# The experts' first product with 128-wide instead of 64-wide weight blocks

### What is the reference?

```python
def expert_choice_ffn(h, router_w, w1, w3, w2):
    ...
    gate, idx = lax.top_k(aff.T, cap)
    xe = xf[idx]
    hid = jax.nn.silu(jnp.einsum('ecd,edf->ecf', xe, w1)) * jnp.einsum('ecd,edf->ecf', xe, w3)
    ye = jnp.einsum('ecf,efd->ecd', hid, w2) * gate[..., None].astype(h.dtype)
    out = jnp.zeros_like(xf).at[idx.reshape(-1)].add(ye.reshape(-1, D).astype(xf.dtype))
    return out.reshape(B, T, D)
```

### What was edited?

The inner loop over the two 64-feature halves of a block now has one step of 128 features, for `w1` and for `w3`. Each matmul takes 128 weight columns and writes all 128 PSUM partitions of the block; there are half as many. Sums, order over `k`, semaphores, loads and everything else are the same.

```diff
                         for k in range(KD):
                             rhs = xeT[:, k // 4, CAP * (k % 4):CAP * (k % 4) + CAP]
-                            for c in range(0, P, 64):
-                                last = pe.matmul(lin_of(j, f)[c:c + 64, :], w[:, k, f * P + c:f * P + c + 64], rhs,
+                            n = P
+                            for c in range(0, P, n):
+                                last = pe.matmul(lin_of(j, f)[c:c + n, :], w[:, k, f * P + c:f * P + c + n], rhs,
                                                  start=(k == 0), stop=(k == KD - 1))
```

### Where does the old version spend its time?

How to read it: one execution, slowest core, us unless ns; L and a number is a source line. 1 busy time by engine, 2 the same in 40 slices (tenths; PEclk the granted TensorE clock), 3 DMA queues, 4 the chain that set the end, 5 groups by cost and what they waited for, 6 DMA issues and landing times.

```text
span 1813.6 us, 40314 instructions
## 1 busy us (share of the span) xinstructions
PE 1588.8 (88%) x17797; PEld 1051.5 (58%) x17797; DVE 680.9 (38%) x1411; ACT 437.5 (24%) x742; POOL 253.6 (14%) x263
## 2 busy tenths in 40 slices
PE   5999989999798789899999999888889959877976
PEld 2554436645366567666655477566665546665755
DVE  4534676722711111113149465554461342111112
ACT  3145315510311111113011254523220320000100
POOL 0000000000111111000000044355430011112111
PEclk9999999999899999898999999999899979888988
DMA  9534434052899999934211100011117159999981
GB/s 349 183 134 159 155 118 99 1 232 100 333 307 358 369 343 353 339 74 156 91 49 50 47 1 1 2 49 65 58 40 319 54 192 354 328 334 359 335 283 23
DMA packets 89967, 326.27 MB, mean 180 GB/s; under 512 B 11556, under 2 KB 17304, under 8 KB 81592
## 3 DMA queue, kind: packets, MB, share of 16 engines
q1 hardware_dynamic: 75824, 284.80, 42.8%
q0 software_dynamic: 9648, 32.65, 6.7%
q10 hardware_dynamic: 4312, 6.03, 0.9%
HBM read 301.30 MB, written 22.16 MB: 178 GB/s over the span
## 4 chain that ended last, share of the span: by engine, by line
PE 69%; DVE 7%; issue 7%; ACT 1%; DMA 1%; POOL 0%; POOLq 0%; ACTq 0%; DVEq 0%
PE pairs L225 18%; PE pairs L1611 17%; PE pairs L1623 6%; PE pairs L1628 3%; PE pairs L1594 2%; PE pairs L1251 2%; PE pairs L358 1%; PE pairs L2154 1%; PE pairs L2134 1%; PE pairs L1265 1%; PE pairs L2360 1%; PE pairs L2117 1%; PE pairs L2371 1%; PE pairs L749 1%; DVE arena L1535 1%
## 5 line engine op out<-in xcount | busy, mean ns | idle before, releaser
L225 PE MATMUL pairs<-hT,ring 128*128 128x128 f32 (+1 forms) x1120 | 306.0, 435 | 2.2 <-ACT hT L372 2.2
L1611 PE MATMUL pairs<-arena 128*64 128x80 f32 x5632 | 228.5, 247 | 77.0 <-issue 76.0
L1611 PEld LDWEIGHTS pairs<-arena 128*64 128x64 f32 x5632 | 221.5, 149 | 89.7 <-issue 89.6
L225 PEld LDWEIGHTS pairs<-hT,ring 128*128 128x128 f32 x1120 | 170.3, 192 | 138.5 <-issue 138.4
L372 ACT ACTIVATE arena<-pairs 128x512 f32<-128x512 f32 (+6 forms) x214 | 124.6, 598 | 390.4 <-PE pairs L225 126.4
L225 PE MATMUL pairs<-ring,hT 128*128 128x512 f32 (+1 forms) x448 | 178.4, 557 | 0.0
L1685 DVE TENSOR_TENSOR arena<-arena,pairs 128x160 f32<-128x160 f32 x64 | 20.6, 321 | 350.1 <-PE pairs L1611 350.1
L225 PEld LDWEIGHTS pairs<-ring,hT 128*128 128x128 f32 x448 | 84.4, 190 | 90.1 <-issue 87.1
L1611 PE MATMUL pairs<-arena,ring 128*64 128x80 f32 x2560 | 93.2, 233 | 8.3 <-issue 8.2
L1611 PEld LDWEIGHTS pairs<-arena,ring 128*64 128x64 f32 x2560 | 90.4, 137 | 13.8 <-issue 13.8
L1623 PE MATMUL pairs<-arena 128*64 128x512 f32 x352 | 83.1, 599 | 0.5 <-issue 0.3
(11 more groups left out here) (402 smaller groups left out, 2253.3 us busy)
## 6 DMA issues: line engine op xcount, KB each, us to landing
arena<-in_exp_w SPq DMA_DIRECT2D x66, 2048.0 KB, 12.0
ring<-in_exp_w SPq DMA_DIRECT2D x30, 2048.0 KB, 16.5
ring<-in_w_mod SPq DMA_DIRECT2D x24, 2048.0 KB, 8.3
ring<-in_w_in_ab SPq DMA_DIRECT2D x5, 2048.0 KB, 13.2
ring<-in_w_in_cd SPq DMA_DIRECT2D x5, 2048.0 KB, 8.4
ring<-in_w_out SPq DMA_DIRECT2D x4, 2048.0 KB, 11.0
h_rows<-arena POOLq DMA_DIRECT2D x10, 512.0 KB, 3.5
arena<-moe_rows ACTq DMA_DIRECT2D x4, 640.0 KB, 6.6
```

The lines of the kernel that those rows point to most:

```text
L225: last = pe.matmul(out, lhs(k), rhs(k), start=(k == 0), stop=(k == KD - 1))
L1611: last = pe.matmul(lin_of(j, f)[c:c + 64, :], w[:, k, f * P + c:f * P + c + 64], rhs, start=(k == 0), stop=(k == KD - 1))
```

### How fast was the old version?

| | |
|---|---|
| median of 3 runs | 1811.71 us (1809.51 to 1817.16) |
| the profiled execution's own time | 1815.41 us |
| its span in the profile | 1813.6 us, 40314 instructions |
| PE (TensorE matmuls) | 1588.8 us busy, 88% |
| PEld (weight loads, beside PE) | 1051.5 us busy, 58% |
| DVE / ACT / POOL | 38% / 24% / 14% |
| mean granted TensorE clock | 0.945 |
| moved by DMA | 326.27 MB, mean 180 GB/s |
| chain that ended last: PE pairs L1611 | 17% of the span |

### What was expected?

TensorE was taken to set the pace in the expert stages, through the first product's full-width loads. From 1812 us, +157 for loads, -45 for stalls and -20 for clock and weight waits gave 1904 us, range 1845 to 1960.

### Did it help?

Slower: a run takes 4.2% more time than it did.

| | before | with 128-wide blocks |
|---|---|---|
| median | 1810.61 us (1808.6 to 1817.16, 4 runs) | 1887.25 us (1886.31 to 1890.11, 4 runs) |
| span of the profiled execution | 1813.6 us | 1888.3 us |
| instructions | 40314 | 32122 |
| PE busy | 1588.8 us, 88% | 1749.0 us, 93% |
| PEld busy | 1051.5 us, 58% | 1215.7 us, 64% |

The kernel became slower: ratio 1.0419, 95% interval 1.039 to 1.0449.

A forecast was written before the change was run, and what follows sets the result against it.

The forecast's parts named there:

- a load of 109 ns against 71 ns for the pair, 157 us: In the experts' first product, a full-width record takes 109 ns against 71 ns for two halves: +157 us.
- about 40 of 85 us of stalls remain: In the expert loop, fewer instructions and slower TensorE hide more instruction fetching; 5 us stays in eight repeated rounds: -45 us.
- 20 us from fewer clock drops and less waiting on weights: Fewer stalls should also mean fewer clock drops and less waiting on weight transfers: -20 us.
- The way to the other side: In the first product, full-width loads hide behind 80 streaming columns and only stalls go: about 1760 us; chance of faster 0.09.

### Why was the prediction right?

Main cause, stated outright: with 128-wide blocks each record waits for its load of 128 weight columns, and such loads follow one another every 112 ns. In the kernel before the two 64-wide halves of a block ran side by side, and the same work took 70.3 ns a pair. An undisturbed expert went from 15.53 to 20.75 us, 32 x 5.22 = 167 us over both layers. Stalls of TensorE that no other engine caused ("issue" in the page, 84.2 us ahead of the first product) and a slow clock (31.5 us), 116 us together, were lost before the change and vanished with it.

**Which of load, streaming and number of records sets the pace.** At full clock a 128-wide record follows the last one by 111 to 112 ns, whether 80 columns move (after the change), 40 (with the moving columns split in two and the weights loaded for each part) or one (in another stage of the kernel before). So the price is that of the load. It isn't fixed for every record: with the halves one after the other, 64-wide records in the same half followed one another every 69 to 70 ns, where the load alone took 55 ns and the 80 moving columns are worth 67 ns by the pace of 512-column records (an estimate). Two halves strictly in sequence would thus take 139 ns; alternating they took 70.3, so the second half ran beside the first at almost no cost. Before the change a load hid behind the moving columns of its half; after it, the load is the longer of the two. The Trainium skill, "TensorE: Matmul & The Clock Gate", section "LDWEIGHTS (loading the stationary operand)", puts a load at its columns divided by 1.2 GHz, which gives as estimates 106.7 ns for 128 and 53.3 ns for 64; the 112 and 55 ns of the traces agree to 5%, at full clock, while at a granted clock of 0.50 a load of 128 took twice that, 213 to 216 ns. The Trainium skill, "TensorEngine Tiling (Array Packing)", section "Key Properties", says that different tiles can load and multiply in parallel; the 70.3 ns of the alternating pair, against 139 ns for the two in sequence, bear it out here.

**The step "a load of 109 ns against 71 ns for the pair, 157 us".** Right in kind and nearly in size. The price came from matmuls with one moving column at half clock (213 ns at a granted clock of 0.51, taken to full clock); the same matmuls at full clock, earlier in that trace, show 111 to 112 ns. Measured were 112.9 and 70.3 ns as means of a product, and 167 us for whole experts.

**The step "about 40 of 85 us of stalls remain".** Mis-sized. It took for granted that a jump back to the loop's start always costs a fetch of 5 us. All of the 84.2 us went: in the loop's later rounds no 16 KB instruction transfer was left (158 in the program before, 74 after). With only one of the two matrices full-width there were 78 transfers and no stalls either, at a faster pace than after the change; with the halves in sequence, which is as slow as the change but has all the old records, there were 158 transfers and 41.9 us of stalls, and with the moving columns split, slower still, 158 transfers and 27.0 us. A slower TensorE thus hides a part of the fetching, and a shorter loop ends it. Counted by the rows, matmuls and loads of a round of three experts are 1872 before, 1488 with one matrix full-width and 1104 after, with 29 recorded control instructions beside them each time; the limit lies between the first two. That the body then stays in an instruction memory is read from the missing transfers, not observed directly. The Trainium skill, "Runtime: NRT & Kernel Launch", section "Instruction fetch mechanics", gives TensorE 2048 instructions, refilled in blocks of 16 KB. The 16 KB packets agree; the 1901 instructions recorded for a round before would fit, though, and were fetched again in each later round, so the limit that counts here is lower than that or instructions are missing from the records, which no run tells.

**The step "20 us from fewer clock drops and less waiting on weights".** Near in size, and by luck: of its two parts one had nothing to win, since the profile shows no wait of TensorE for weights in the expert stages before, and the other was partly eaten up by a loss that the step didn't foresee. The two expert stages before took 302.4 + 310.3 us, 115.7 more than 32 experts at 15.53; without the stalls that is 115.7 - 84.2 = 31.5 us, which lies in slower records, for TensorE had hardly any other idle time there. Behind a stall of 5.42 us 72 records took 55 ns each at a granted clock of 0.67, against 35 undisturbed; the mean granted clocks of the rounds were 0.91 to 0.97 in all but one. After the change they were 1.00, and that loss was gone. Against it stands the first expert after the change: in the 14 us ahead of it TensorE had been busy for only 7.56 us and the mean granted clock was 0.62; through the first product it was 0.50, and the full-width records didn't lift it: 27.59 us against 14.45. It rose in the following stretch, with 512 moving columns (0.72 from 537 to 544 us). That cost 13 us, and net 18 us were won. The kernel before also began its first expert at 0.50, but there the clock was 1.00 from 512 us on (the first record came at 504.94), and the loss was 2.9 us (11.85 against 9.00).

**The sum.** +167.0 - 84.2 - 31.5 + 13.2 = +64.5 us in the expert stages, which took 43.8 + 20.7 us longer; the 31.5 and 13.2 us are what the paces and the stalls leave over, so that the sum closes shows nothing by itself. Outside them the profiled execution was 10 us longer, where the program is the same. The stretches ahead of the first expert stage and between the two took 1186.7 us together before and 1196.9 after; in the three kernels of the experiments, where they are the same too, they took 1186.2, 1192.6 and 1197.6 us. So the 10 us are within the spread of executions, whose cause stays open. The forecast was 1904 us, the kernel took 1887.25. It came so near because errors offset one another: 39 us too little was taken off for the stalls, and 10 us too little put on for the pace and 10 us for the rest of the program.

**The way to the other side.** The prediction named a full-width load that hides behind the streaming columns, with about 1760 us (its own terms for stalls and clock would give 1747 to 1767). The load didn't hide, 112 ns against the 69 of the columns. But the other half of that case, stalls that go, can be had for less: with one matrix in each form the kernel took 1784.03 us, 1.8% less than the kernel before, run beside it (1818.72 us). An expert took 18.19 us there, 2.66 more than before or 85 us in all, and the 84.2 us of stalls went: the two cancel. What is left is the gain: the expert stages took 292.2 + 290.2 us, 30 less than before, nearly the 31.5 us that slow records behind the stalls and in the first expert had cost.

### What carries over to other kernels?

Where few columns stream past each block of weights, as 80 did here, a full-width load can set TensorE's pace: look for matmuls in the same trace with hardly any moving columns, they give its price, best at the clock of your stage, and compare it with the price of the moving columns. Alternating the halves of the array may then pay, for two halves side by side took 70 ns here where one full block took 112. Read distances from start to start before you trust a mean: 56.8 ns a record was the mean of two paces and the price of nothing. Count also the instructions of a hardware loop: stalls marked "issue" at fixed places of each round, with 16 KB instruction transfers beside them, can end at once when the body gets short enough. Such stalls cost more than their own time when the records behind them run at a lower clock. A change that trades pace for stalls may be worth making in part.

### What did the runs show of the hardware?

The price of a load follows the granted clock: 128 columns took 112 ns at 1.00 and 214 to 216 ns at 0.50 (40 and 80 columns moving). At half clock, 1.2 GHz, a stream of full-width loads with 80 moving columns didn't bring the clock back in the 27.59 us of the first expert, but held 2.4 GHz through all others; with 40 moving columns the clock was 0.50 in the first expert's first product and 0.54 in the third's, and in the second layer, where such records began at 1.00, it fell to 0.50 (1.00 from 2178 to 2180 us, 0.63 to 2182, 0.50 after that) while TensorE was busy without a gap.

Before the change, DMA looked full at a share of 0.97 and 351 GB/s, and weights seemed the next limit. With one matrix full-width a round ran at 374 to 383 GB/s and TensorE still had no gap:

```profile
544.00:599.00 55.00, 55.00 (x760) 43.63 (x752) 7.71 (x18) 9.23 (x14) 7.00 (x6) 1.00 1.01 374
599.00:654.00 55.00, 55.00 (x755) 43.56 (x749) 7.71 (x18) 8.85 (x14) 7.00 (x6) 1.00 1.02 383
```
